# An encoder layer with a Fourier mixer: host-transposed input, folded tokens ahead of the z projection, and a smaller transform

### Which function is being tuned?

```python
h   = rms_norm(x, pre_g)                                  # (B, 2048, 1024)
u_a, v_a, g_a, z_b, g_b = split(h @ w_in)                 # 512 columns each
a = spatial_gating(gelu(u_a), gelu(v_a), ...) * silu(g_a) # LN of v, 128x128 position mixing in chunks of 128, 4 heads

def fourier_mix(z, w_f, b_f):
    zg = z.reshape(bsz, s, 4, 128)
    f = jnp.fft.fftn(zg, axes=(1, 3), norm="ortho").real  # over 2048 tokens and 128 channels of a group
    y = jnp.einsum('bsgc,gce->bsge', f, w_f) + b_f
    return y.reshape(bsz, s, 512)

b = fourier_mix(z_b, w_f, b_f) * silu(g_b)
y = concat[a, b] @ w_out
x = x + rms_norm(y, post_g)
```

### What does the change do?

The host puts the tokens in the order 256n..256n+255, then their mirrors 2048-256n-1 downward, for block n, and hands x over twice: as it was, and transposed. The transposes are gone: x in rows only serves the sum of squares and the final addition; the row factors go out to a DRAM scratch and come back broadcast over all partitions (`rw`), and VectorE multiplies the transposed x by them (`h`). VectorE then makes the sum `he` and the difference `ho` of tokens s and -s (`fold`). The z weights are multiplied by channel cosines and sines once (`WZ`, fp32), so that z is projected from `he` for the cosine columns and from `ho` for the sine columns: eight groups a batch, each of 8 matmuls with 260 columns and 8 with 252, in place of sixteen of 8 with 512, and one group `zN` for token 1024. The transform runs in five tiles: even tokens in two halves (A2, A0; 257 columns), odd tokens in AO (512), each combined by ScalarE and VectorE into `T`; one row of each group goes through a small DMA. B is one 512-column matmul a quarter instead of eight of 257 or 255. The output projection waits for all 16 B results of the batch. PSUM has eight banks for groups instead of six.

```diff
 # steps: a batch's fourth block and what follows it
-        for kind, g in (("A", 0), ("A", 1), ("B", 0), ("A", 2), ("B", 1), ("A", 3), ("B", 2), ("B", 3)):
-            for j in range(4):
-                yield (kind, 16 * b + 4 * g + j)
+                tasks = z(n) + [("zN", b)] + four("u", n) + four("v", n) + four("gb", n) + four("ga", n) + four("gate", n)
+                tasks += tile(0) + tile(1) + tile(2) + tile(3) + out(0, (0, 1, 2, 3)) + tile(4) + out(1, (0, 1, 2, 3)) + out(2, (0, 1, 2, 3)) + out(3, (0, 1, 2, 3))
...
 # TensorE
-                if kind == "s1b":
-                    for k in range(8):
-                        t = h.transpose(out=pT[n % 2][:, k, :], in_=xb[n % 2][:, k * 128:(k + 1) * 128], identity=ident[:])
...
-                        if kind == "z":
-                            lhsT, rhs = H[:, k, j:512:4], wi[:, k, c0:c0 + 512]
+                elif kind in ("zO", "zA", "zB"):
+                    if kind == "zO":
+                        cols_ = slice(256 * (o % 2) + 1, 256 * (o % 2) + 256, 2)
+                    else:
+                        cols_ = slice(0 if kind == "zA" else 2, 512, 4)
+                    for part, f in ((slice(63, 128), he), (slice(0, 63), ho)):
+                        for k in range(8):
+                            m = h.matmul(pz[:, :, part], lhsT=f[:, k, cols_], rhs=wiz[:, k, :, part], start=k == 0, stop=k == 7)
...
+                elif kind in ("A2", "A0", "AO"):
+                    if kind == "AO":
+                        for t in range(4):
+                            m = h.matmul(pm[rows, :], lhsT=zt[:, t, hh, cs], rhs=(sinO if sine else cosO)[:, t, :], start=t == 0, stop=t == 3)
+                    else:
+                        for t in range(2):
+                            m = h.matmul(pm[rows, 0:KE], lhsT=zt[:, t0 + t, hh, cs], rhs=mat[:, t, 0:KE], start=t == 0, stop=t == 1 and not last)
...
                 elif kind == "B":
-                    for n, (idx, slot) in enumerate(BSPEC[q]):
-                        m = h.matmul(out[:, 0:NJ], lhsT=WB[:, g, idx, :], rhs=vnG[:, g % 2 * 8 + slot, 0:NJ], start=n == 0, stop=n == 3)
-                    for n, (idx, slot) in enumerate(BSPEC_UP[q]):
-                        m = h.matmul(out[:, NJ:512], lhsT=WB[:, g, idx, :], rhs=vnG[:, g % 2 * 8 + slot, 255:0:-1], start=n == 0, stop=n == 3)
+                    w, rhs = ((0, T[:, g, 0, 0:512]), (1, T[:, g, 0, 1:513]), (1, T[:, g, 1, 512:0:-1]), (0, T[:, g, 1, 511::-1]))[q]
+                    m = h.matmul(pM[bank[kind, o, 0]][:], lhsT=WB[:, g, w, :], rhs=rhs, start=True, stop=True)
...
                 elif kind == "wf":
-                            if e == 0 and dh == 0 and i % 4 == 0:
-                                m._wait_ge(bo_done, 16 * b + 12 + i // 4 + 1)
+                            if e == 0 and dh == 0 and i == 0:
+                                m._wait_ge(bo_done, 16 * b + 16)
 # ScalarE
+                elif kind == "A2":
+                    h.activation(out=E2[o % 2][rows, 0:KE], in_=pM[bank[kind, o, 0]][rows, 0:KE], func=AF.Copy)._wait_ge(mm["A2"], o + 1).then_inc(e2_done, 1)
 # VectorE
+                elif kind == "h":
+                    in1 = rb[:].rearrange("p (a c) -> p a c", a=2).unsqueeze(1).broadcast_to([128, 2, 2, 256])
+                    h.tensor_tensor(out=out, in0=in0, in1=in1, op=ALU.mult)._wait_ge(ld_xt[i], 16 * (n + 1)).then_inc(h_done, 1)
+                elif kind == "fold":
+                    if b >= 1 and blk == 0:
+                        for s in range(4):
+                            h.wait_ge(st_out[s], 64 * b)
+                    h.tensor_tensor(out=he[:, :, fs], in0=Hn[:, :, 0:256], in1=Hn[:, :, 256:512], op=ALU.add)._wait_ge(carry_done, o + 1).then_inc(fold_done, 1)
+                    h.tensor_tensor(out=ho[:, :, fs], in0=Hn[:, :, 0:256], in1=Hn[:, :, 256:512], op=ALU.subtract).then_inc(fold_done, 1)
+                elif kind == "A0":
+                    h.tensor_tensor(out=E[o % 2][rows, 0:KE], in0=pm[rows, 0:KE], in1=E2[o % 2][rows, 0:KE], op=ALU.add)._wait_ge(mm["A0"], o + 1).then_inc(ev_done, 1)
+                    h.tensor_tensor(out=E[o % 2][rows, 512:256:-1], in0=pm[rows, 0:256], in1=E2[o % 2][rows, 0:256], op=ALU.subtract).then_inc(ev_done, 1)
+                elif kind == "AO":
+                        if TILES[i][:3] == "cos":
+                            for g, ps in ((2 * pr, slice(0, 64)), (2 * pr + 1, slice(64, 128))):
+                                h.tensor_tensor(out=T[ps, g, 0, 0:512], in0=pm[ps, :], in1=Eo[ps, 0:512], op=ALU.add).then_inc(t_done, 1)
+                                h.tensor_tensor(out=T[ps, g, 1, 0:512], in0=Eo[ps, 0:512], in1=pm[ps, :], op=ALU.subtract).then_inc(t_done, 1)
```

More of the change, by code:

```diff
@@ L19 @@
 EPS = 1e-6
-NJ = 257
-NJP = 258
+KE = 257
+KP = 258
 COL0 = {"z": 1536, "v": 512, "u": 0, "gb": 2048, "ga": 1024}
[L24 to L29, removed]
[3 rows of a table removed]
-BSPEC_UP = {0: ((1, 0), (1, 3), (3, 1), (2, 2)),
[3 rows of a table removed]
-def steps(NB):
-    n_units = NB * 16
-    deferred = []
-    for k in range(8):
[L44 to L61, removed]
-    for b in range(NB):
[L63 to L97, removed]
-        for kind, g in (("A", 0), ("A", 1), ("B", 0), ("A", 2), ("B", 1), ("A", 3), ("B", 2), ("B", 3)):
-            for j in range(4):
-                yield (kind, 16 * b + 4 * g + j)
@@ new lines, with four, z, dft @@
+WIN_ORDER = ("u", "v", "gb", "ga")
+N_STG = 8
+TILES = ("nyq", "cos0", "sin0", "cos1", "sin1")
+def steps(NB):
+    N = 4 * NB
+    def four(kind, n):
+        return [(kind, 4 * n + j) for j in range(4)]
+    def z(n):
+        return [("zO", n)] + ([("zA", n // 2), ("zB", n // 2)] if n % 2 else [])
+    def dft(b):
+        def tile(i):
+            return [("A2", 5 * b + i), ("A0", 5 * b + i), ("AO", 5 * b + i)]
+        def out(g, qs):
+            return [("B", 16 * b + 4 * g + q) for q in qs]
+        return tile, out
+    def before_next(n):
+        m = n + 1
+        if m >= N:
+            return {}
+        at = {0: [("x", 4 * m)], 2: [("x", 4 * m + 1)], 4: [("x", 4 * m + 2)], 6: [("x", 4 * m + 3)], 8: [("rw", m)],
+              10: [("h", 4 * m)], 12: [("h", 4 * m + 1)], 14: [("h", 4 * m + 2)], 16: [("h", 4 * m + 3)]}
+        if m % 4:
+            at[18] = [("fold", m)]
+        return at
+    def run(tasks, at):
+        for i, t in enumerate(tasks):
+            yield t
+            yield from at.get(i, ())
+    for j in range(4):
+        yield ("x", j)
+    yield ("win", 0)
+    yield ("rw", 0)
+    yield from four("h", 0)
+    yield ("win", 1)
+    yield from four("u", 0)
+    for j in range(4):
+        yield ("x", 4 + j)
+    yield ("rw", 1)
+    yield from four("h", 1)
+    yield from four("v", 0)
+    yield ("win", 2)
+    yield from four("u", 1)
+    yield ("win", 3)
+    yield from four("v", 1)
+    yield ("wz_ld", 0)
+    yield ("late", 0)
+    yield from four("gb", 0)
+    yield from four("gb", 1)
+    yield from four("ga", 0)
+    for k in range(8):
+        yield ("WZ", k)
+    yield ("fold", 0)
+    yield from z(0)
+    yield ("fold", 1)
+    yield from run(four("gate", 0) + four("ga", 1) + z(1) + four("gate", 1),
+                   {0: [("x", 8)], 1: [("x", 9)], 2: [("x", 10)], 3: [("x", 11)], 4: [("rw", 2)], 6: [("h", 8)], 7: [("h", 9)], 8: [("h", 10)], 9: [("h", 11)], 10: [("fold", 2)]})
+    for b in range(NB):
+        for blk in range(4):
+            n = 4 * b + blk
+            if n < 2:
+                continue
+            at = before_next(n)
+            if blk == 0:
+                tasks = four("u", n) + four("v", n) + z(n) + four("gb", n) + four("ga", n) + four("gate", n)
+                at[1] = [("fold", n)]
+            elif blk < 3:
+                tasks = z(n) + four("u", n) + four("v", n) + four("gb", n) + four("ga", n) + four("gate", n)
+                if n == 2:
+                    for k in range(8):
+                        at.setdefault(3 + 2 * k, []).append(("wo", k))
+                    at.setdefault(19, []).append(("tz", 0))
+            else:
+                tile, out = dft(b)
+                tasks = z(n) + [("zN", b)] + four("u", n) + four("v", n) + four("gb", n) + four("ga", n) + four("gate", n)
+                tasks += tile(0) + tile(1) + tile(2) + tile(3) + out(0, (0, 1, 2, 3)) + tile(4) + out(1, (0, 1, 2, 3)) + out(2, (0, 1, 2, 3)) + out(3, (0, 1, 2, 3))
+            yield from run(tasks, at)
@@ L105, in steps @@
         yield ("wb", 16 * b + 15)
+GROUPS = ("R", "WZ", "zO", "zA", "zB", "zN", "u", "v", "gb", "ga", "gate", "A2", "A0", "AO", "B", "wf")
 def bank_tables(order, n_banks):
     bank, before, owner, n = {}, {}, {}, 0
-    groups = [("R", 0), ("WB", 0), ("WB", 1)] + [s for s in order if s[0] in ("z", "v", "u", "gb", "ga", "gate", "A", "B", "wf")]
-    for kind, o in groups:
-        for half in range(2 if kind in ("A", "wf") else 1):
+    for kind, o in [("R", 0), ("R", 1)] + [s for s in order if s[0] in GROUPS]:
```

(189 more changed lines are left out.)

595 lines of the change are left out of this document (325 added, 270 removed), and 6 rows, old and new, of tables (BSPEC, BSPEC_UP).

### What does the profiler show before the change?

The page is one execution under the profiler, slowest core; times in us unless marked ns, Lnnn a source line. Parts: engine busy times, 40 slices in busy tenths (PEclk is TensorE's granted clock), DMA queues, the critical chain, the costliest instruction groups (busy, mean ns, idle before and its releaser), DMA issues.

```text
span 1051.3 us, 15488 instructions; the slowest of 8 cores (1041.9 to 1051.3 us)
## 1 busy us (share of the span) xinstructions
PE 951.5 (91%) x5309; PEld 511.7 (49%) x5394; DVE 495.8 (47%) x813; ACT 468.2 (45%) x877; POOL 274.4 (26%) x584
## 2 busy tenths in 40 slices
PE   2359979989999999989999999998999999998994
PEld 2124434458444544448444444547544444447541
DVE  1452322537674334437675325327675325227674
ACT  2323556641336556551235656551235555541231
POOL 1111322220343222320343222230243223220242
PEclk8669989989999999999999999999999999998997
DMA  6850343210694112110595111110496120000386
GB/s 192 260 187 21 89 172 120 83 40 12 225 299 167 60 41 80 41 41 2 195 297 192 59 60 61 61 41 1 161 296 225 44 78 21 1 1 2 128 274 239
DMA packets 36220, 120.02 MB, mean 114 GB/s; under 512 B 4656, under 2 KB 4784, under 8 KB 36016
## 3 DMA queue, kind: packets, MB, share of 16 engines
q1 hardware_dynamic: 26928, 85.46, 26.3%
q0 software_dynamic: 9216, 33.56, 8.0%
HBM read 85.45 MB, written 33.55 MB: 113 GB/s over the span
## 4 chain that ended last, share of the span: by engine, by line
PE 81%; DVE 7%; issue 5%; DMA 5%; POOL 1%; ACT 1%; SPq 1%; ACTq 0%; DVEq 0%; POOLq 0%
PE p_pM L346 50%; PE p_pM L402 21%; PE p_pM L372 5%; DMA s_guT<-w_in 3%; PE p_pT L327 2%; DVE p_pM L534 2%; DMA s_sgbT<-w_in 1%; PE p_pM L384 1%; PE p_pM L388 1%; DVE s_sgbT L561 1%; DVE s_guT L538 1%; DVE s_vnG L553 1%; DVE s_vnG L554 1%; DMA s_xbuf<-x 0%; POOL s_stt L594 0%
## 5 line engine op out<-in xcount | busy, mean ns | idle before, releaser
L346 PE MATMUL p_pM<-s_hT,s_wi 128*128 128x512 bf16 x1504 | 338.8, 379 | 1.7
L346 PE MATMUL p_pM<-s_wi,s_hT 128*128 128x512 bf16 x995 | 229.8, 387 | 18.1 <-DVE s_guT L538 8.6
L346 PEld LDWEIGHTS p_pM<-s_hT,s_wi 128*128 128x128 bf16 x1536 | 148.5, 98 | 171.1
L346 PEld LDWEIGHTS p_pM<-s_wi,s_hT 128*128 128x128 bf16 x1024 | 107.7, 107 | 128.4 <-ACT s_hT L430 14.8
L485 ACT ACTIVATE s_gv<-p_pM 128x512 f32<-128x512 f32 x128 | 75.2, 593 | 177.9 <-PE p_pM L402 177.9
L534 DVE SCALAR_TENSOR_TENSOR p_pM<-p_pM,s_cols,s_cst 128x512 f32<-128x512 f32 x64 | 48.1, 752 | 194.8 <-PE p_pM L358 194.8
L402 PE MATMUL p_pM<-s_wo,s_sgbT 128*128 128x512 bf16 x504 | 119.9, 379 | 0.4
L402 PE MATMUL p_pM<-s_wo,s_guT 128*128 128x512 bf16 x496 | 119.5, 379 | 0.8
L573 DVE TENSOR_TENSOR s_z_sb<-p_pM,s_postg 128x512 f32<-128x512 f32 x128 | 82.4, 685 | 70.7 <-ACT s_gv L485 70.7
L604 POOL TENSOR_TENSOR s_guT<-s_guT,s_sga 128x512 bf16<-128x512 bf16 x64 | 73.6, 1152 | 160.8 <-ACT s_sga L463 160.8
L509 DVE TENSOR_SCALAR s_xb<-s_xbuf,s_stt 128x1024 bf16<-128x1024 f32 x64 | 48.0, 752 | 118.6 <-POOL s_stt L594 118.6
(11 more groups left out here) (51 smaller groups left out, 848.4 us busy)
## 6 DMA issues: line engine op xcount, KB each, us to landing
s_xbuf<-x SPq DMA_DIRECT2D x64, 512.0 KB, 3.3
s_vnG<-x SPq DMA_DIRECT2D x64, 512.0 KB, 5.6
out<-s_vnG POOLq DMA_DIRECT2D x64, 512.0 KB, 5.6
s_sgbT<-w_in SPq DMA_DIRECT2D x24, 256.0 KB, 5.6
s_guT<-w_in SPq DMA_DIRECT2D x16, 256.0 KB, 5.8
s_xbuf<-w_out SPq DMA_DIRECT2D x8, 512.0 KB, 4.4
s_DA<-da SPq DMA_DIRECT2D x1, 2064.0 KB, 12.4
s_postg<-postg_bc SPq DMA_DIRECT2D x1, 512.0 KB, 13.2
```

The costliest lines, as they stand in the source:

```text
L346: m = h.matmul(out, lhsT=lhsT, rhs=rhs, start=k == 0, stop=k == 7)
```

### What were the times without the change?

| what | value |
|---|---|
| median of 3 runs | 1053.92 us (1052.25 to 1054.76) |
| the profiled execution, time / span | 1053.23 us / 1051.3 us |
| spans of the 8 cores | 1041.9 to 1051.3 us |
| PE busy | 951.5 us (91%) |
| PE weight loads, DVE, ACT, POOL busy | 511.7, 495.8, 468.2, 274.4 us |
| chain that ended last | PE 81%, DVE 7%, issue 5%, DMA 5% |
| moved by DMA | 120.02 MB |
| PE busy and granted clock, 26 to 52 us | 9.43 us, 0.63 |
| PE busy and granted clock, 52 to 78 us | 12.02 us, 0.68 |
| PE busy and granted clock, 78 to 104 us | 24.69 us, 1.00 |

### What happened to the run time?

Slower: a run takes 41.8% more time than it did.

| | before | after |
|---|---|---|
| median | 1053.88 us | 1494.03 us |
| ratio (interval) | | 1.418 (1.414 to 1.421) |
| span of the profiled execution | 1051.3 us | 1493.1 us |
| PE busy | 951.5 us | 873.0 us |
| first output projection begins at | 259.5 us | 396.4 us |

A forecast was written before the change was run, and what follows sets the result against it. The prediction took TensorE to bound the kernel where the change acts. It summed 1054 - 77 (blocks) + 22 (stretch and low clock) + 3 (opening) + 5 (batch boundaries) = 1007, less some old waits: 1003 us, range 972 to 1030.

The forecast's parts named there:

- TensorE bounds the kernel where the change acts: Output projection, blocks and second half of a transform stretch: TensorE alone in the chain, busy 91% of the span.
- The removed work: Blocks: transposes (7.2 us) and narrower z matmuls (12.1 us) save 19.3 us a batch, 77 us in all.
- the narrower z matmuls: z projection in the blocks: 128 matmuls of about half the columns at 0.114 us each, 14.6 us instead of 27.6.
- 19 us a batch: Blocks of one batch: 19.3 us less, from transposes removed and z matmuls of about half the columns.
- 1.5 us for it: Each batch boundary: 1.5 us added for the fold that waits for the last store.
- The transform stretch: Transform stretch: VectorE combining takes 34 to 35 us against 32, TensorE two thirds idle; 3 us put on.
- 22 us in all: Stretch and matmuls behind it: 3 us longer plus 2 to 3 us at a low granted clock, about 22 us.
- One term of that sum: Transform stretch: VectorE's 257-wide (0.43 us) and 512-wide (about 0.69 us) combining passes over five tiles, put at 17 us.
- The opening: Kernel start: building z weights (about 8 us) and 4 MB more input, against no transposes; 3 us added.
- The rival that I named: Transform chain runs tile after tile without overlap, 55 us a batch, 1085 us total; chance of slower 0.05.

The follow-up runs named there:

- the better order alone: Kernel after, with squares and store two blocks ahead, loads of x first, factors behind the second, transposed x at the previous block's end; 4-byte pieces kept: 1293.12 us.
- the 16-byte runs on top of it: Same reordering of the kernel after, with the factor store in 128 pieces of 16 bytes as well: 1142.01 us, ratio to before 1.087.

### Why was the prediction wrong?

The prediction was 1003 us and faster; the kernel takes 1494.03 us against 1053.88.

**The main cause.** The change sends the 512 row factors of a block to DRAM and back before the transposed x can be scaled. The store, 512 pieces of 4 bytes, takes 20.00 us in the block that was followed and 9.5 to 20.4 us in the others of the slowest core (about 10 us by itself, and about as much again where the neighbouring core's store goes first), the core's other transfers stand still meanwhile, and it stands in a row with the loads of x, the squares and the loads of the transposed x, a row that starts only when the block before starts. A block takes 61 us where it took 38, with TensorE idle for the last 25. With the store in pieces of 16 bytes alone the kernel took 1240.34 us (253.7 us of the 440 back); with store and load of the factors left out, h being x times one, it took 1093.74 us (400.3 us back). With the squares and their loads left out too it took 1031.06 us.

**The step that failed: "TensorE bounds the kernel where the change acts".** That was read from the chain of the kernel before, and the sum subtracted 77 us of TensorE's work as if the blocks stayed bound by it. The new preparation of the next block (load, square, power, store, load, product, fold) was given no length at all. Its pieces could have been laid end to end from the diff: four loads of x through one buffer, and the page before had 3.3 us from issue to landing for each; the store, whose 20 us no row of before could have told; the loads queued behind it. They make 61 us in the trace, more than the 36 us of work that TensorE has in a block (busy for 35.76).

**The removed work: its pace was sized rightly.** The sum took 77 us off for the transposes and for z. TensorE's busy time fell by 78 us, but that this is near is chance: the matmuls of the transform, which the 77 leave out, fell from about 145 to about 78 us busy by themselves, and others grew. What the runs confirm is the pace of the narrower z matmuls: with the factors, the squares and their loads left out, 16 take 1.79 us without a wait before them, 0.112 us each, against 0.114. But behind a wait, in the kernel after, 16 such matmuls take 3.66 us: the granted clock is 0.50 there (583 to 586 us), the 1.2 GHz level, and for the 23 us before it TensorE had no matmul. So a wait in front of z also doubles its first 16 matmuls.

**Even without the new transfers the blocks would not have given 19 us a batch.** The sum took 19.3 us off each batch. In the run without factors, squares and their loads, a batch takes (956.3 - 230.1)/3 = 242.1 us between starts of the output projection, before 240.0. The block's fold, behind gate work on VectorE or behind the last stores, holds TensorE for about 15 us a batch; I had put 1.5 us for it, for the stores alone. With the 6 us that the stretch and the projection take longer (below), that uses up the 19.3 and a little more. All that this run gains is in the opening, where its first projection starts at 230.1 us in place of 259.5.

**The transform stretch was right.** It was put at 34 to 35 us, bound by VectorE, against 32; the windows of one batch show 37 against 34, with VectorE busy for 35.46, and 58 us against 55 for the projection behind it, whose granted clock is 0.95. The extra is 6 us a batch, as forecast (22 us in all). One term of that sum was added up wrongly: ten passes of 0.43 us and sixteen of 0.69 make 15.3 us and not 17. The trace has 15.1 us a batch for them.

**The opening was wrong.** I put 3 us; the first projection starts 136.9 us later. The blocks of the first batch run the same row of load, square, store and load: with the factors' store and load left out it starts at 273.8 us, so 122.6 of the 136.9 us are theirs.

**The rival that I named was the wrong one:** a transform chain without overlap, at 55 us a batch and 1085 us in all. It lies in the stretch, which behaved; the loss is in the blocks, which I had counted as a gain.

### What carries over to other kernels?

When work is taken off the bounding engine by adding a preparation on others, lay the preparation's delays end to end, from what starts it to what it releases, and compare them with the time of one turn of the loop; busy shares do not show this. A value that crosses from partitions to the free axis through DRAM goes in runs as long as the layout can be made to give: here a change of which token lies in which partition gave back 254 us. Moving a slow transfer off the path pays only in part if the other transfers wait while it runs: the better order alone gave back 201 us, and the 16-byte runs on top of it another 151.

### What did the runs show of the hardware?

A store of 2 KB from 128 partitions took 20.00 us in 512 pieces of 4 bytes and 1.89 us in 128 pieces of 16. The store in small pieces has two lengths. In the chain of the kernel after, in the first batch on core 4:

```profile
252.46 9.55 DMA rs_rows<-s_stt
```

On this core the first five took about 10 us each and all later ones 19 to 20. The traces of all cores show what goes with it: the store of the neighbouring core (0 and 1, 2 and 3, 4 and 5, 6 and 7). From the second block on, the two stores of a pair are issued within 4.3 us of each other, each counted from its core's first instruction. In 59 of these 60 cases the one issued first took 8.5 to 13.1 us and the other 16.3 to 20.9. In the run with the loads of the transposed x ahead of that of the factors, 46 of the 60 pairs of stores were more than 5 us apart, and there none took more than 14.9 us (median 10.2). So a store takes about 10 us by itself; that the second one waits for its neighbour's is the reading that fits both runs. What the two cores share in it, the runs do not show.

The core whose store is the short one gains nothing by it, because its loads wait while the other's runs. In one block of the kernel after, core 4's store took 20.00 us from 546.61; the chain and a window of core 5 at that time read:

```profile
545.28 9.17 DMA rs_rows<-s_stt
...
555.78 8.51 SPq L335
...
564.34 13.60 DMA s_xt<-xT
```

```profile
555.00:565.00 10.00, 1.50 (x19) 1.07 (x17) 0.00 (x0) 0.60 (x1) 1.87 (x2) 0.81 0.03 5
```

SPq L335 is SyncE issuing the loads of the transposed x; the last number of the window is what moved, 5 GB/s. Core 5 has the short store in 11 of 16 blocks and core 4 in 5, and they took 1488.8 and 1493.1 us. With the squares and the store moved two blocks ahead and the small pieces kept, 18 us passed at 3 GB/s behind such a store, with loads of 512 KB issued for the last 12 of them.

The Trainium skill, in "DMA: Bandwidth & Descriptors" (Anatomy of one DMA), gives about 2.0 us of fixed time for a transfer, most of it the receipt of the write; the 1.89 us in pieces of 16 bytes agree, and neither the 9.55 us nor the 20.00 us is a fixed delay of that kind.
